# Small sample matmuls of a hybrid decoder's first layer, placed among the large matmuls of a projection unit

**Profiler page.** How to read it: one execution, slowest core, us unless ns; L and a number is a source line. 1 busy time by engine, 2 the same in 40 slices (tenths; PEclk the granted TensorE clock), 3 DMA queues, 4 the chain that set the end, 5 groups by cost and what they waited for, 6 DMA issues and landing times.

```text
span 2137.9 us, 40075 instructions
## 1 busy us (share of the span) xinstructions
PE 2107.7 (99%) x15422; PEld 2041.8 (96%) x15422; DVE 1636.2 (77%) x2438; ACT 894.4 (42%) x1316; POOL 174.0 (8%) x151
## 2 busy tenths in 40 slices
PE   8999999999999999999999999999999999999998
PEld 8998788899999999999999999899999999999997
DVE  8886767598797787787768767658887877877866
ACT  5314551355334343343345555525443443343442
POOL 0000000001021020120100000000210210210201
PEclk9999999899999999999999999999999999999999
DMA  4333323331111111111111111011111111111112
GB/s 176 127 94 114 92 91 125 123 119 40 60 59 39 59 58 40 59 49 49 59 48 51 55 43 40 32 59 41 40 49 63 45 39 59 59 39 59 59 40 82
DMA packets 59139, 140.80 MB, mean 66 GB/s; under 512 B 6416, under 2 KB 30640, under 8 KB 59056
## 3 DMA queue, kind: packets, MB, share of 16 engines
q1 hardware_dynamic: 52720, 121.84, 17.1%
q0 software_dynamic: 3888, 14.16, 2.0%
q10 hardware_dynamic: 2448, 3.64, 0.5%
HBM read 120.62 MB, written 18.99 MB: 65 GB/s over the span
## 4 chain that ended last, share of the span: by engine, by line
PE 88%; DVE 7%; issue 2%; DMA 1%; ACT 1%; SPq 1%; DVEq 0%; POOL 0%; ACTq 0%; POOLq 0%
PE acc L757 26%; PE acc L1221 20%; PE acc L1166 19%; PE ms L1166 10%; PE ms L1221 7%; PE ms L757 3%; DVE TT L2154 2%; PE acc L1006 1%; DVE XL L2157 1%; DVE WL L2154 1%; DVE X L2154 1%; DMA WR<-in_w_mlp 0%; DVE XL L2154 0%; DVE HB L2157 0%; DMA WR<-in_w_stream 0%
## 5 line engine op out<-in xcount | busy, mean ns | idle before, releaser
L757 PE MATMUL acc<-XH,WH 128*128 128x352 f32 x1072 | 356.4, 332 | 9.8 <-ACT XP L1673 2.6
L757 PE MATMUL acc<-XL,WH 128*128 128x352 f32 x1072 | 346.4, 323 | 0.0
L757 PE MATMUL acc<-XH,WL 128*128 128x352 f32 x1048 | 339.6, 324 | 0.0
L1221 PE MATMUL acc<-HH,WH 128*128 128x264 f32 x1176 | 335.6, 285 | 0.0
L1221 PE MATMUL acc<-HL,WH 128*128 128x264 f32 x1176 | 335.2, 285 | 0.0
L1221 PE MATMUL acc<-HH,WL 128*128 128x264 f32 x1176 | 334.9, 285 | 0.0
L2154 DVE TENSOR_TENSOR X<-X,acc 128x528 f32<-128x528 f32 (+2 forms) x358 | 262.8, 750 | 61.2 <-PE acc L757 55.8
L2154 DVE TENSOR_TENSOR WL<-WR,WH 128x512 fp32r<-128x512 f32 (+1 forms) x195 | 160.0, 822 | 85.6 <-ACT WH L1398 60.8
L757 PEld LDWEIGHTS acc<-XH,WH 128*128 128x128 f32 x1072 | 203.2, 190 | 22.3 <-issue 15.7
L1221 PEld LDWEIGHTS acc<-HH,WH 128*128 128x128 f32 x1176 | 221.1, 188 | 1.8 <-DVE HB L2157 1.1
L1221 PEld LDWEIGHTS acc<-HH,WL 128*128 128x128 f32 x1176 | 221.4, 188 | 0.0
(11 more groups left out here) (468 smaller groups left out, 5174.8 us busy)
## 6 DMA issues: line engine op xcount, KB each, us to landing
WR<-in_w_mlp SPq DMA_DIRECT2D x64, 512.0 KB, 3.2
WD<-in_w_mlp SPq DMA_DIRECT2D x64, 512.0 KB, 3.3
WR<-in_w_stream POOLq DMA_DIRECT2D x27, 512.0 KB, 4.2
WR<-in_w_stream SPq DMA_DIRECT2D x24, 512.0 KB, 3.3
X<-in_x_t SPq DMA_DIRECT2D x8, 528.0 KB, 9.5
LA<-in_x_t SPq DMA_DIRECT2D x24, 176.0 KB, 2.4
xz_scratch<-LA SPq DMA_DIRECT2D x24, 176.0 KB, 1.8
X<-xz_scratch SPq DMA_DIRECT2D x8, 528.0 KB, 6.7
```

Of the source, the lines that this page charges most:

```text
L757: return pe.matmul(out, lhs, rhs, start=start, stop=stop)
L1221: last = pe.matmul(B_PAIR[q][:, h, :], ring(w, at)[:, q * P:(q + 1) * P], x[:, h, :], start=p in (D_S1, D_A11, D_A12) and k == 0 and j == ...
```

**Starting point.**

- median of 3 runs: 2137.48 us (2129.21 to 2141.83)
- the profiled execution: 2139.78 us, span 2137.9 us
- TensorE matmul busy: 2107.7 us, 99% of the span
- VectorE busy: 1636.2 us, 77%
- ScalarE busy: 894.4 us, 42%
- chain that ended last: TensorE 88%, VectorE 7%
- granted TensorE clock, mean: 0.991

**Task.**

```python
q_t = qb * jnp.exp(cum) * (dk ** -0.5)
k_t = kb * jnp.exp(-cum)
k_end = kb * jnp.exp(last - cum)
scores = jnp.where(mask, jnp.einsum('nbhid,nbhjd->nbhij', q_t, k_t), 0.0)
o_intra = jnp.einsum('nbhij,nbhje->nbhie', scores, vb)

def step(state, inp):
    q_c, k_c, v_c, dec = inp
    o = jnp.einsum('bhid,bhde->bhie', q_c, state)
    state = jnp.exp(dec)[..., 0, :, None] * state + jnp.einsum('bhjd,bhje->bhde', k_c, v_c)
    return state, o
...
o = rmsnorm(o, g_head.reshape(GLA_HEADS, GLA_DV)).reshape(bsz, slen, GLA_V_WIDTH) * jax.nn.silu(g.astype(f32))
...
mix = jnp.concatenate([o, z], axis=-1).astype(x.dtype) @ w_out
```

**Modification.**

`z_unit` takes a function `small(j)` and calls it ahead of each of its twelve large matmuls, j = 0 to 11; `sample_outputs` and `sample_states` are cut into twelve shares. Units 16 to 19 each carry one block of the samples' work, in the order in which the blocks ran before. No matmul is added or left out. Each block's semaphore is now raised with the last share, just ahead of the unit's twelfth large matmul.

```diff
-            def z_unit(u):
+            def z_unit(u, small=None):
 
                 j, c = u // 3, u % 3
                 n, col = STREAM["ez0"] + j // 2, j % 2 * 512
+                if small:
+                    small(0)
                 if u == 0:
                     pe.wait_ge(xl_done, SPLIT["o"])
...
                 for k in range(4):
                     for i, (w, x) in enumerate(PASSES):
+                        if small and k + i:
+                            small(3 * k + i)
                         last = mm(z_bank(u), w[:, n % SLOTS, col + k * P:col + (k + 1) * P], XOPS[x](4 + k)[:, cols_of(c)],
                                   k == 0 and i == 0, k == 3 and i == 2)
                 last.then_inc(ez_done, 1)
...
-            def sample_outputs(p):
-
-                if p == 0:
-                    pe.wait_ge(smc_ready, 1)
-                    pe.wait_ge(o_read, 2 * NGC)
-                pe.wait_ge(ss_in[p], 16)
-                for e in range(2):
...
+            def share(n, j):
+                return range(n * j // 12, n * (j + 1) // 12)
+
+            def sample_outputs(p, j):
+
+                if j == 0:
+                    if p == 0:
+                        pe.wait_ge(smc_ready, 1)
+                        pe.wait_ge(o_read, 2 * NGC)
+                    pe.wait_ge(ss_in[p], 16)
+                    for e in range(2):
...
-                for s in range(NB):
+                for s in share(NB, j):
                     last = pe.matmul(two[:, :, s * NS:(s + 1) * NS], SS[p][:, s, :], qs[:, :, s * NS:(s + 1) * NS],
                                      start=False, stop=(p == 1 and s == NB - 1), skip_group_check=True)
-                last.then_inc(so_done, 1)
...
+                if j == 11:
+                    last.then_inc(so_done, 1)
...
+            def sample_states(p, j):
+
+                if j == 0:
+                    pe.wait_ge(smk_ready, p + 1)
+                    pe.wait_ge(s_ready, 2 * NGC)
+                for n in share(2 * NB, j):
+                    s, e = n // 2, n % 2
+                    h = 2 * p + e
+                    last = pe.matmul(glb[64 * e:64 * e + 64, GLB[SKV[p][s // 4]], (s % 4) * P:(s % 4 + 1) * P],
+                                     KX[0:32, p, s * P + 64 * e:s * P + 64 * e + 64], vs[:, h * P:(h + 1) * P],
+                                     start=True, stop=True)
+                if j == 11:
+                    last.then_inc(skv_done, 1)
...
             sample_scores()
             z_unit(15)
-            sample_outputs(0)
-            z_unit(16)
-            sample_outputs(1)
-            z_unit(17)
-            sample_states(0)
-            z_unit(18)
-            sample_states(1)
-            z_unit(19)
+            z_unit(16, lambda j: sample_outputs(0, j))
+            z_unit(17, lambda j: sample_outputs(1, j))
+            z_unit(18, lambda j: sample_states(0, j))
+            z_unit(19, lambda j: sample_states(1, j))
             pe.wait_ge(sst_ready, 4)
             pe.wait_ge(so_read, 1)
             pe.wait_ge(ez_read, 19)
```

More of the change, by code:

```diff
@@ L1058, in sample_scores @@
                 last.then_inc(sm_done, 1)
-            def sample_outputs(p):
-                if p == 0:
-                    pe.wait_ge(smc_ready, 1)
-                    pe.wait_ge(o_read, 2 * NGC)
-                pe.wait_ge(ss_in[p], 16)
-                for e in range(2):
-                    h, at = 2 * p + e, p * 64 + e * 32
-                    pe.matmul(glb[:, GLB[2], at:at + 32], vs[:, h * P:(h + 1) * P], SC[0:32, 0, at:at + 32],
-                              start=(h == 0), stop=False, skip_group_check=True)
+            def share(n, j):
+                return range(n * j // 12, n * (j + 1) // 12)
@@ new lines, in sample_outputs @@
+            def sample_outputs(p, j):
[5 more added lines that the diff above has]
+                    for e in range(2):
+                        h, at = 2 * p + e, p * 64 + e * 32
+                        pe.matmul(glb[:, GLB[2], at:at + 32], vs[:, h * P:(h + 1) * P], SC[0:32, 0, at:at + 32],
+                                  start=(h == 0), stop=False, skip_group_check=True)
```

**Forecast.** The prediction took TensorE to bound the kernel where the change acts; 5.23 us from the higher clock less 1.3 us for the new wait gave a net 3.9 us, so 2134 us, range 2127.5 to 2141.5 us.

**Outcome.** The edit cost 0.9% of the run time.

The kernel became slower: 2156.05 us in the median (2150.52 to 2160.64, 7 runs) against 2137.48 us before (2129.21 to 2142.93, 7 runs), a ratio of 1.009 with a 95% interval of 1.0067 to 1.0112. The prediction was 2134 us, at most 2141.5 us. The profiled execution took 2150.52 us, with a mean granted clock of 0.992.

The account below looks back on a forecast made before the run.

Parts of the forecast that it names:

- I take the small matmuls to cost as much spread as in a block: Units 16 to 19: spreading the small matmuls among the large ones adds nothing to their own time.
- Small matmuls in blocks lower the clock, spread ones keep it up: Units 16 to 19: TensorE drops to 1.2 GHz behind each run of small matmuls; spread ones keep 2.4 GHz.
- The forecast's strongest way to the other side: Units 16 to 19 stay at 1.2 GHz, 3.82 us each, 1.6 us more; kernel 2140.4 us; higher clock held somewhat likelier.
- The size of the gain (5.23 us): Large matmuls of units 16 to 19 at the kept clock give back 1.26 + 0.55 + 1.71 + 1.71 us.
- The new wait for the last states: Before the head sums: TensorE waits for VectorE's two adds, 1.28 us, hidden by unit 19 before; about 1.3 us back.

**Why the prediction was wrong.**

The main cause of the loss is the change of shape between the states' weights (32 rows, 64 columns) and the units' (128 rows, 128 columns). With the outputs spread and the states left in blocks the kernel took 2131.99 us, with the states spread as well 2156.05 us; with the states spread and their weights given 128 rows and 128 columns, which leaves no change of shape (and makes the new states other values), it took 2134.83 us. In the spread units TensorE changes shape 24 times in a unit. At each change the trace shows 0.17 us without a weight load, a load begins 0.08 us ahead of its matmul in place of 0.32 us, and a large matmul takes 0.36 us and not 0.16 us. The Trainium skill's page TensorEngine Tiling (Array Packing), section Tiling Modes, says that changing the tiling mode drains the engine, and lists 128x64 and 32x128 as modes of their own; the trace agrees in that the loads stop for both, and puts the price at about 0.2 us for each change.

The changes act in two ways. Between the profile with the states in blocks and that of the changed kernel, the time from unit 18 to the end of the first head sums grows from 11.6 to 33.0 us, by 21.5 us. The changes of shape themselves are 9.2 us of it at full clock (24 pairs of a share and a large matmul at 0.715 us are 17.2 us, the blocks with their units 8.0 us; with weights of 128 rows and 64 columns, where the clock held, the spread units measured 17.4 us). The lower clock, which came with weights of 32 rows in twelve shares, is 8.5 us in the two units and 3.1 us in the head sums. The wait for the adds is 0.8 us.

Point by point:

- **"I take the small matmuls to cost as much spread as in a block": this step failed for the states.** Units 18 and 19 with their states take 8.0 us with the states in blocks at full clock, and 25.6 us with them spread. About 9.2 us of that are the changes of shape and 8.5 us the lower clock. With weights of 128 rows and 128 columns, in the same number and places, the two units take 11.0 us, and a large matmul no longer than in an undisturbed unit. Cutting the states into three shares and not twelve brought the kernel to 2135.88 us. For the outputs the step held: their weights have the units' own shape, and units 16 and 17 with them take 8.96 us, where 2 x (0.56 + 1.88 + 2.11) = 9.1 us is the sum of their blocks and of two units at full clock.
- **Small matmuls in blocks lower the clock, spread ones keep it up: right for the spread outputs, wrong for the states.** With the outputs spread, units 16 and 17 hold the clock at 1.00 (2.4 GHz) in all seven profiles. With the states left in blocks behind them, the two undivided blocks ran at 1.00 and took 1.89 us each, so a block alone does not lower it. It was the spread states that came with the fall, to 0.50 after seven shares in one profile and after three in another. The forecast's strongest way to the other side had the lower clock, but at 3.82 us for a unit's large matmuls and 2140.4 us, since it made the same assumption on the small ones.
- **The size of the gain (5.23 us): one execution was taken for all, and a term was left out.** The profile of before has about 20 us at a clock of 0.50 between 384 and 412 us, which alone brings the mean of a run to 0.995. Nine of 25 later runs of the same kernel have a mean clock of 0.996 or 0.997 (2129.9 to 2134.5 us), which is 13 to 17 us at 0.50 in the whole run, so they can't have lost that much there. And the low clock had also slowed the states' own blocks, 3.61 us each in place of 1.89 us; the forecast counted the large matmuls alone. With only the outputs spread the median moved by 3.5 us, and its interval reaches no change.
- **The new wait for the last states: right, and somewhat smaller.** I forecast 1.3 us. The head sums begin 1.34 us after the last share of the states, but unit 19's twelfth large matmul runs in that time, and TensorE stands idle for 0.80 us. The sums themselves then took 6.64 us in place of 3.95 us, as the clock was still low; that was not in the forecast.

The two profiled executions differ by 10.7 us, and the changed stretch by 12.2 us: the changed kernel came to it 2.45 us sooner (379.85 and 382.30 us), and lost about 1 us behind it. Against an execution in which the clock holds, the stretch costs about 21.5 us more, by the profile with the states in blocks. The 18.6 us between the medians lie between the two; how often the kernel of before loses its clock there was not shown. Two profiles of the changed kernel (2150.52 and 2157.13 us) differ by 6.6 us, 5.6 us of which arise ahead of the changed stretch. What makes the clock fall with weights of 32 rows in twelve shares, and hold with 128 rows and 64 columns at the same pace, stays open too: the weight loads were as sparse in both, busy for 53% of the time where the clock held and for 52% before it fell.

**What to carry to other kernels.**

Before small matmuls are set among large ones, compare the rows and columns of their weights in the trace: in the same shape the mix cost nothing that could be seen and the clock stayed up, in another shape each visit cost about 0.4 us at full clock beside the matmuls' own time. Matmuls of another shape belong in few, long groups: with three in a unit, two units took 9.9 us in place of 8.0 us with one, with twelve 17.2 us at full clock and 25.6 us as the clock fell. And a loss that comes from the granted clock should be sized from several executions, since it is not in all of them.

**What the runs showed of the hardware.**

- A change of rows alone (32x128 among 128x128) and one of columns alone (128x64) both left 0.17 us without a weight load ahead of the small matmuls' loads; the large matmul took 0.36 us with either, as with 32x64.
- With the states' weights at 128x64 and twelve shares in a unit, the granted clock stayed at 1.00 over the 17.1 us of both units; at 32x64, with the same 0.36 us steps at the start, it fell to 0.50, and so it did at 32x128. At 32x64 in three shares, or in one block ahead of each unit, it stayed at 1.00.
- Two and four recorded matmuls of 32x64 between large ones took the same time, 0.36 us at full clock and 0.61 to 0.62 us at half. At 32x128 two took 0.41 us and four 0.64 us at full clock.
